# Extra expert groups interleaved phase by phase with fixed ones, on a ring of whole 1 MB weight matrices

### Which function is being tuned?

```python
hid = jax.nn.silu(jnp.einsum('bnd,edf->bnef', h, p['moe_w1'])) * jnp.einsum('bnd,edf->bnef', h, p['moe_w3'])
return jnp.einsum('bnef,efd->bnd', hid * gate.astype(h.dtype)[..., None], p['moe_w2'])
```

### What was edited?

The groups become phases: A (all of `w1`), B (all of `w3`), C (`w2`). Four fixed groups are hosts (1, 3, 5, 6); each has one extra group as a guest, and the phases of the two alternate: host A, guest A, host B, guest B, host C, guest C. The three places of 4 MB are a ring over all phases: phase k goes into place k mod 3 once phase k - 3 is done. An up phase now multiplies into one half of the accumulator bank (256 columns) over all eight tiles of the contraction. Fixed loads are whole matrices of 1 MB, and a guest's gathers are one per matrix (12 per group) where there were 20. The guest has buffers of its own for gathered tokens and scatter matrix. SyncE's and GpSimd's loops over the layers are unrolled, and SyncE waits at the start of layer 1 for each place's last phase where it waited for all of them at the end of the loop.

```diff
-ORDER = (0, 1, 8, 2, 9, 3, 10, 4, 11, 5, 6, 7)
+HOSTS = (1, 3, 5, 6)
+PHASES = []
+for n_ in range(STATIC):
+    PHASES += [(n_, PART_A)]
+    if guest(n_) is not None:
+        PHASES += [(guest(n_), PART_A)]
...
+PLACES = 3
...
-            with sp.Fori(0, L) as l:
+            for l in range(L):
                 def free(g):
                     if g >= RING:
                         sp.wait_ge(*unit_done.at(l, g - RING + 1))
-                        held(sp)
+                    elif l > 0:
+                        sp.wait_ge(*phase_done.at(l - 1, last_of_place(g // QUAD) + 1))
+                    held(sp)
...
-                    for w, name in enumerate(("moe_w1", "moe_w3")):
-                        sp.dma_start(into[:, w * 1024:(w + 1) * 1024],
-                                     a[name][l, e].rearrange("(p h j) n -> p h (j n)", p=P, h=2)[:, part, :]).then_inc(fixed_landed[part].sem, 16)
...
+                    g, part = PHASES[k]
+                    src = a[("moe_w1", "moe_w3", "moe_w2")[part]][l, QUAD * g + b]
+                    sp.dma_start(quarter(k, b), src.rearrange("(p j) n -> p (j n)", p=P)).then_inc(fixed_landed[k % PLACES].sem, 16)
...
+                for k in range(PLACES, len(PHASES)):
+                    if PHASES[k][0] < STATIC:
+                        sp.wait_ge(*phase_done.at(l, k - PLACES + 1))
+                        held(sp)
+                        for b in range(QUAD):
+                            fixed_load(k, b)
...
+                    pool.wait_ge(*phase_done.at(l, k - PLACES + 1))
+                    held(pool)
+                    for b in range(QUAD):
+                        col = QUAD * (g - STATIC) + b
+                        pool.indirect_dma_start(out=quarter(k, b), out_offset=None,
+                                                in_=a[("moe_w1", "moe_w3", "moe_w2")[part]].rearrange("l e (p j) n -> (l e p) (j n)", p=P),
...
-                    for jj in range(4):
+                    for j in range(KT):
                         for b in range(QUAD):
...
+                            ins = pe.matmul(U[spill][CAP * b:CAP * b + CAP, c0:c0 + FF], xg[spill][:, j, CAP * b:CAP * b + CAP],
+                                            quarter(k, b)[:, j * FF:j * FF + FF], start=(j == 0), stop=(j == KT - 1))
+                    ins.then_inc(phase_done.sem, 1)
...
+                for n in range(STATIC):
+                    earlier, now = guest(n - 1), guest(n)
                     up(n, PART_A)
+                    if now is not None:
+                        gather(now)
+                        turn_back(now)
                     if n > 0:
-                        scatter(n - 1)
+                        scatter(n - 1 if earlier is None else earlier)
+                    if now is not None:
+                        up(now, PART_A)
                     up(n, PART_B)
-                    if n + 1 < NG_ALL:
+                    if n + 1 < STATIC:
                         gather(n + 1)
+                    turn_hidden(n)
+                    if now is not None:
+                        up(now, PART_B)
+                    if n + 1 < STATIC:
+                        turn_back(n + 1)
                     down(n)
-                scatter(NG_ALL - 1)
+                    if now is not None:
+                        turn_hidden(now)
+                        scatter(n)
+                        down(now)
+                scatter(STATIC - 1)
```

More of the change, by code:

```diff
@@ L86, with guest, down_before, last_of_place @@
 COLS = NE + EXTRA
-ORDER = (0, 1, 8, 2, 9, 3, 10, 4, 11, 5, 6, 7)
-NG_ALL = len(ORDER)
-assert sorted(ORDER) == list(range(STATIC + SPILL))
+NG_ALL = STATIC + SPILL
 NOWHERE = 4096.0
+HOSTS = (1, 3, 5, 6)
+assert len(HOSTS) == SPILL and max(HOSTS) < STATIC - 1
 PART_A, PART_B, PART_C = range(3)
-PART_DMAS = (2 * QUAD, 2 * QUAD, QUAD)
+def guest(n):
+    return STATIC + HOSTS.index(n) if n in HOSTS else None
+PHASES = []
[3 more added lines that the diff above has]
+        PHASES += [(guest(n_), PART_A)]
+    PHASES += [(n_, PART_B)]
+    if guest(n_) is not None:
+        PHASES += [(guest(n_), PART_B)]
+    PHASES += [(n_, PART_C)]
+    if guest(n_) is not None:
+        PHASES += [(guest(n_), PART_C)]
+PLACES = 3
+GATHERS = [0]
+for n_ in range(STATIC - 1):
+    GATHERS += ([guest(n_)] if guest(n_) is not None else []) + [n_ + 1]
+BS = [g for g, part in PHASES if part == PART_B]
+CS = [g for g, part in PHASES if part == PART_C]
+assert len(PHASES) == 3 * NG_ALL and sorted(GATHERS) == list(range(NG_ALL))
+def down_before(g):
+    at = [n for n in range(STATIC) if (guest(n) == g if g >= STATIC else n + 1 == g)]
+    if not at:
+        return None
+    n = at[0]
+    if g < STATIC and (guest(n) is not None or n == 0):
+        return None
+    return guest(n - 1) if guest(n - 1) is not None else n - 1
+DOWN_BEFORE = [down_before(g_) for g_ in range(NG_ALL)]
+def last_of_place(place):
+    return max(k for k in range(len(PHASES)) if k % PLACES == place)
+def loads(place, until, fixed):
+    return sum(k % PLACES == place and (g < STATIC) == fixed for k, (g, part) in enumerate(PHASES[:until]))
 def win_at(u):
@@ L271, in build @@
         tok_hi, tok_lo = (sb(f"tok_{part}", [P, NS, KT, P], F32R) for part in ("hi", "lo"))
-        xg = sb("xg", [P, KT, P])
+        xg = [sb("xg", [P, KT, P]), xn[:, 0:4, :].rearrange("p k (i t) -> p (k i) t", t=P)]
         pick = sb("pick", [P, NS, P], F32R)
         gpick = sb("gpick", [P, NS, P])
-        back = [sb(f"back{i}", [P, T], F32R) for i in range(2)]
+        back = [sb(f"back{i}", [P, T], F32R) for i in range(4)]
         gslot = [sb(f"gslot{i}", [P, 2]) for i in range(2)]
@@ L295, in build @@
         name = sb("name", [P, 2, EXTRA])
-        rows = [sb(f"rows{i}", [P, EXTRA], U32) for i in range(3)]
+        rows = sb("rows", [P, EXTRA], U32)
         B = [ctx.enter_context(nc.psum_tensor(f"bank{i}", [P, 512], F32)) for i in range(8)]
@@ L323, in build @@
         unit_done = signal("unit_done", PRE)
[L324 to L327, removed]
+        fixed_landed = [signal(f"fixed_landed{i}", loads(i, len(PHASES), True) * QUAD * 16, 16) for i in range(PLACES)]
+        spill_landed = [signal(f"spill_landed{i}", loads(i, len(PHASES), False) * QUAD * 16) for i in range(PLACES)]
+        phase_done = signal("phase_done", len(PHASES), 16)
+        ada0_landed = [x.sem for x in fixed_landed + [phase_done]] + [sem(f"ada0_landed{i}") for i in range(4, 8)]
         act_chain = signal("act_chain", ACT_STEPS)
@@ L452, in build @@
         gpick_ready = signal("gpick_ready", NG_ALL)
-        xg_psum = signal("xg_psum", NG_ALL)
+        xg_psum = signal("xg_psum", 2 * NG_ALL)
+        y_half = signal("y_half", NG_ALL)
         back_psum = signal("back_psum", NG_ALL)
@@ L470, in build, with quarter, landed, nth @@
         block = ctx.enter_context(nc.Block())
-        def quarter(part, b):
-            u = QUAD * part + b
+        def quarter(k, b):
+            u = QUAD * (k % PLACES) + b
             return ring[:, u, :] if u < RING else ring2[:, u - RING, :]
[L477 to L485, removed]
+        def landed(k):
+            fixed = PHASES[k][0] < STATIC
+            place = k % PLACES
+            return (fixed_landed if fixed else spill_landed)[place], loads(place, k + 1, fixed) * QUAD * 16
+        def nth(order, g):
+            return order.index(g) + 1
         def ring_wait(eng, l, slot, k):
@@ L575, in _, with fixed_load @@
                     ada_unit(u)
[L577 to L582, removed]
-                    for w, name in enumerate(("moe_w1", "moe_w3")):
-                        sp.dma_start(into[:, w * 1024:(w + 1) * 1024],
-                                     a[name][l, e].rearrange("(p h j) n -> p h (j n)", p=P, h=2)[:, part, :]).then_inc(fixed_landed[part].sem, 16)
-                for part in range(3):
+                def fixed_load(k, b):
+                    g, part = PHASES[k]
+                    src = a[("moe_w1", "moe_w3", "moe_w2")[part]][l, QUAD * g + b]
+                    sp.dma_start(quarter(k, b), src.rearrange("(p j) n -> p (j n)", p=P)).then_inc(fixed_landed[k % PLACES].sem, 16)
+                for k in range(PLACES):
                     for b in range(QUAD):
-                        u = QUAD * part + b
+                        u = QUAD * k + b
                         if u < RING:
@@ L596, in _ @@
                         held(sp)
[L597 to L607, removed]
+                        fixed_load(k, b)
[4 more added lines that the diff above has]
+                        for b in range(QUAD):
+                            fixed_load(k, b)
+                    if k == 6 and l + 1 < L:
+                        for dst, src in vectors(l + 1):
                             sp.dma_start(dst, src).then_inc(vec_landed.sem, 16)
[L610 to L613, removed]
+            sp.wait_ge(*vec_landed.at(L - 1, 0))
         @block.gpsimd
@@ L626, in _ @@
                 pool.dma_start(dst, src).then_inc(par_landed.sem, 16)
```

(202 more changed lines are left out.)

34 lines of the change are left out of this document (15 added, 19 removed).

### What did one profiled run look like?

One profiled execution on the slowest core, in us unless ns is written; L12 is line 12 of the kernel. 1 busy time (PEld: TensorE's weight loads), 2 busy tenths in 40 slices (PEclk: granted clock), 3 DMA queues, 4 the chain that ended last, 5 costly groups with the idle time before them and its releaser, 6 DMA issues.

```text
span 1076.2 us, 17005 instructions
## 1 busy us (share of the span) xinstructions
PE 856.7 (80%) x6613; PEld 521.6 (48%) x6613; DVE 386.2 (36%) x731; ACT 250.8 (23%) x486; POOL 205.6 (19%) x223
## 2 busy tenths in 40 slices
PE   4699899968687797968449999996889879895755
PEld 3288567753243353433126965685434435342313
DVE  1439984354021121210035788626422112121003
ACT  2447144230000010100026632614101001010002
POOL 4000100030517244200000001003052724430000
PEclk9599899968799998988878998998888899898887
DMA  9945848699996959699962495669978596979981
GB/s 331 338 125 205 308 176 286 205 341 349 351 350 225 381 192 340 230 411 397 368 214 93 157 365 184 232 208 327 345 293 281 206 376 198 349 239 413 398 358 40
DMA packets 117097, 300.89 MB, mean 280 GB/s; under 512 B 32911, under 2 KB 58434, under 8 KB 108562
## 3 DMA queue, kind: packets, MB, share of 16 engines
q1 hardware_dynamic: 89180, 286.61, 72.6%
q0 software_dynamic: 25296, 11.55, 3.9%
q10 hardware_dynamic: 2534, 1.56, 0.5%
HBM read 392.51 MB, written 1.47 MB: 366 GB/s over the span
## 4 chain that ended last, share of the span: by engine, by line
PE 41%; DMA 29%; SPq 10%; DVE 7%; issue 6%; ACT 4%; POOL 2%; ACTq 0%; DVEq 0%; POOLq 0%
DMA ring<-in_moe_w 24%; PE bank L1331 8%; SPq L584 8%; PE bank L1001 7%; PE bank L1236 5%; PE bank L1350 5%; PE bank L944 3%; DMA ring<-in_moe_w,rows 3%; DMA ada<-in_ada_w 2%; PE bank L1312 2%; SPq L581 2%; PE bank L1123 1%; ACT hT L692 1%; DMA ring<-in_w_in 1%; PE bank L1147 1%
## 5 line engine op out<-in xcount | busy, mean ns | idle before, releaser
L1331 PE MATMUL bank<-ring,xg 128*32 128x512 f32 x1536 | 222.2, 732 | 99.9 <-DMA ring<-in_moe_w 98.7
L1331 PEld LDWEIGHTS bank<-ring,xg 128*32 128x32 f32 x1536 | 54.3, 131 | 246.5 <-issue 133.3
L668 POOL DMA_INDIRECT ring<-in_moe_w,rows x128 | 127.9, 999 | 234.2 <-PE bank L1331 199.6
L1350 PE MATMUL bank<-ring,hidT 128*32 128x512 f32 x768 | 100.9, 672 | 32.3 <-DMA ring<-in_moe_w 15.6
L1771 DVE SCALAR_TENSOR_TENSOR hid<-bank,gslot,act 128x256 f32<-128x256 f32 x24 | 16.3, 678 | 279.4 <-ACT act L892 279.4
L1312 PE MATMUL bank<-pick,tok_hi 128*128 128x128 f32 x384 | 94.3, 290 | 3.2 <-DVE pick L1714 3.2
L1312 PE MATMUL bank<-pick,tok_lo 128*128 128x128 f32 x384 | 93.1, 286 | 0.0
L1312 PEld LDWEIGHTS bank<-pick,tok_hi 128*128 128x128 f32 x384 | 78.0, 203 | 23.1 <-issue 19.6
L892 ACT ACTIVATE act<-bank 128x256 f32<-128x256 f32 x24 | 9.2, 384 | 337.0 <-PE bank L1331 337.0
L1787 DVE TENSOR_TENSOR y_lo<-bank,y_hi 128x512 fp32r<-128x512 f32 x48 | 30.9, 687 | 150.6 <-ACT y_hi L897 150.6
L1312 PEld LDWEIGHTS bank<-pick,tok_lo 128*128 128x128 f32 x384 | 78.2, 204 | 0.0
(11 more groups left out here) (325 smaller groups left out, 1255.3 us busy)
## 6 DMA issues: line engine op xcount, KB each, us to landing
ring<-in_moe_w SPq DMA_DIRECT2D x256, 512.0 KB, 14.2
ring<-in_moe_w SPq DMA_DIRECT2D x64, 1024.0 KB
ring<-in_ada_w SPq DMA_DIRECT2D x48, 1024.0 KB, 7.8
ring<-in_w_in SPq DMA_DIRECT2D x14, 1024.0 KB, 9.2
ada<-in_ada_w SPq DMA_DIRECT2D x8, 1024.0 KB, 24.5
ring<-in_w_out SPq DMA_DIRECT2D x8, 1024.0 KB, 8.5
ring<-in_moe_w,rows POOLq DMA_INDIRECT x160, 6.8
wuq<-in_mla_wuq POOLq DMA_DIRECT2D x3, 768.0 KB, 8.9
```

What stands on the lines that cost most here:

```text
L668: pool.indirect_dma_start(out=quarter(part, b)[:, w * 1024:(w + 1) * 1024], out_offset=None, in_=a[name].rearrange("l e (p h j) n -> (l e ...
L1331: ins = pe.matmul(U[n % 2][CAP * b:CAP * b + CAP, :].rearrange("p (w n) -> p w n", w=2), xg[:, 4 * part + jj, CAP * b:CAP * b + CAP], w, s ...
L1350: ins = pe.matmul(B[5 + i][CAP * b:CAP * b + CAP, :], hidT[:, m, CAP * b:CAP * b + CAP], w, start=(m == 0), stop=(m == 1))
```

### How long did it take before?

| what | value |
|---|---|
| time, median of 3 runs (lowest to highest) | 1075.41 us (1072.95 to 1083.3) |
| profiled execution, its own time | 1078.03 us |
| its span in the trace | 1076.2 us |
| TensorE (PE) matmuls busy | 856.7 us (80%) |
| VectorE, ScalarE, GpSimd busy | 386.2, 250.8, 205.6 us |
| bytes moved by the DMA queues | 300.89 MB, mean 280 GB/s |
| granted TensorE clock, mean | 0.88 of full speed |

### Did it help?

Faster: a run takes 6.1% less time than it did.

The kernel takes 1011.4 us (median), where the one before takes 1075.7 us in the same comparison: ratio 0.939, 95% interval 0.933 to 0.945, some 65 us less. One of the four runs of the kernel after took 1232.0 us at a granted clock of 0.63, in a slower state that the ratio leaves out. The profiled execution took 1012.18 us, its span in the trace 1010.3 us.

A forecast was written before the change was run, and what follows sets the result against it. The prediction saw expert pairs held up by transfers standing still, then bound by TensorE's 37.7 us. Eight pairs at 47 - 40 = 7 us save 56 us: 1075.4 - 56 is about 1019 us, range 985 to 1055 in 8 of 10 cases.

The forecast's parts named there:

- A pair of a fixed and an extra group wastes some 15 us because the transfers stand still as the extra group passes: Expert stage, old order: a pair costs 47 us, a lone fixed group about 31; transfers stand still during the extra group.
- the 47 us that the prediction uses elsewhere: Cost of one pair before the change, from the three pairs between the down projections of groups 1 and 4.
- After the change a 4 MB load is nearly always in flight, so alternating closes the gap: Expert stage: a fixed load is released after every guest phase, keeping 4 MB (10.5 us) nearly always in flight beside PE.
- A pair is then bound by TensorE's 37.7 us of busy time and takes about 40 us: Expert stage after the change: TensorE's 37.7 us, from a 46 us pair, plus a little waiting make about 40 us.
- Fewer issues and the earlier loads at the layer boundary are worth a few us: SyncE and the layer boundary: worth a few us at most, with nothing added to the sum for them.
- the rate in the last fixed groups, 400 GB/s: Expert stage: 12.6 MB at 400 GB/s take a lone fixed group's about 31 us; among pairs, about 298 GB/s.
- The guests' gathers just fit: Guest phases: four gathers at 1.0 us each and a landing of 8.7 us take 12.7 us, inside a third of 40.
- The sum, 7 us in each of eight pairs, 56 us: Both expert stages: eight pairs falling from 47 to 40 us save 56 us, taking 1075.4 to about 1019 us.
- The forecast slow path: Guest phases: gathers behind 4 MB loads take 16.5 us instead of 12.7, a host 50 us, the kernel about 1100 us.

### Why the time was right and the reasons only in part

The main cause: the expert stages are bound by the transfers of the fixed weights, and the change makes these transfers both faster and less interrupted. Three parts make up the 65 us. They go by the ratios, turned into time on 1075.7 us, because the kernel before took 1073.9 to 1078.4 us beside the different runs; each is known to some 9 us either way:

- **Whole 1 MB loads with 8 KB per partition instead of two with 4 KB: 25 to 27 us.** With half rows put back into the kernel after, it took 1034.0 us (ratio 0.964) instead of 1011.4 (0.939); in the old order, with the new form of the work (one matrix per phase, 12 gathers per extra group, up matmuls of 256 columns), half rows took 1058.2 (0.985) and whole ones 1036.1 (0.962). By the times themselves it is 22 to 23 us.
- **Alternating the phases, with the buffers and unrolled loops that go with it: 23 to 25 us.** With the new form of the work and whole rows, the kernel took 1036.1 us (ratio 0.962) in the old order, buffers and loops, and 1011.4 (0.939) with the alternating. With half rows in both, the ratio 0.985 became 0.964.
- **The rest of the new form (fewer gathers, 256-column matmuls, one matrix per phase): 16 us.** Whole matrices per place in the old order, but fetched in half rows, took 1058.2 us. Which of these makes it is open. With all gathers taken out of the kernel before, it fell by 12 us. The rate of the transfers in the 12 us behind a standstill may have a part in it, and hardly through the gathers: 312 GB/s in the kernel before, 325 without any gathers, 375 with half rows whose halves come one right after the other, 397 with whole rows.

Point by point, the prediction:

- **A pair of a fixed and an extra group wastes some 15 us because the transfers stand still as the extra group passes.** Right. In the trace before, the DMA engines moved 35 GB/s for 12 us in such a pair. (The 15 us are 46 less 31; with the 47 us that the prediction uses elsewhere it is 16.) With the extra groups reading an idle tile and no longer holding places, the old order took 978.2 us; with the places held it took 1065.4. That is 87 us for the holding alone. The groups hold their places almost for nothing: all gathers between 765 and 1000 us in layer 1 brought 0.05 MB.
- **After the change a 4 MB load is nearly always in flight, so alternating closes the gap.** Only in part; this step failed. In the ring of three places, where a phase may be loaded once the phase three before it is done, a host's phase C can be loaded only after the guest's phase A, which needs its own token gather first. About 7 us of standstill are left in a pair, as the first of these two windows of the kernel after shows (columns: busy us of PE, weight loads, DVE, ACT, POOL; granted clock; DMA share; GB/s):

```profile
894.00:901.00 7.00, 7.00 (x105) 5.25 (x108) 1.48 (x3) 0.45 (x2) 1.99 (x2) 1.00 0.06 10
901.00:913.00 12.00, 11.17 (x160) 7.96 (x152) 2.72 (x6) 1.81 (x5) 3.98 (x4) 1.00 0.93 354
```

- **A pair is then bound by TensorE's 37.7 us of busy time and takes about 40 us.** Near for a pair that stands beside another, wrong for the stage. From the down projection of host 5 to that of host 6 the kernel after takes 38.0 us, with TensorE busy for 34.9 of them at the full clock (window below) and waiting 2.8 us for weights. With the old order, the extra groups reading an idle tile and holding no place, TensorE needed 35.9 us for a pair at the full clock. The 37.7 us read from the old trace held matmuls at the lower clock behind waits. But the stage still waits 34.4 us for weights in layer 1, of which 2.7 lie in the same pair there. Half rows cost the kernel 27 us at once: of 18.2 us that they added in the two layers between the down projections of groups 0 and 7, only 2.1 fell in the two pairs from host 5 to host 6. A stage bound by TensorE would have absorbed slower loads.

```profile
434.56:472.60 38.04, 34.93 (x432) 22.70 (x433) 6.94 (x12) 5.24 (x12) 11.97 (x12) 1.00 0.85 326
```

- **Fewer issues and the earlier loads at the layer boundary are worth a few us.** For the boundary, right: it took 211.4 us before and 213.5 after. But the sum priced the loads' form at nothing: it took the rate in the last fixed groups, 400 GB/s, as what transfers do whenever they run. In the 12 us behind a standstill the kernel before moved 312 GB/s with the DMA engines busy for 0.96 of the time, and the old order with whole rows 397 GB/s.
- **The guests' gathers just fit.** Right here: 5.4 us of waits for them in layer 1 became none, and layer 0, where the first guest's gathers brought nearly 7.9 MB, has none either. With more owned blocks it is not shown.
- **The sum, 7 us in each of eight pairs, 56 us.** Measured 65. The number came out near by luck: alternating gave 23 to 25 us where all 56 were put down to it, and terms that were left out, the form of the loads (25 to 27 us) and the rest of the new form (16 us), made up for it. The forecast slow path, gathers landing in 16.5 us and holding each phase until a host takes 50 us, did not occur; its 16.5 us was worked out from no row.

### What carries over to other kernels?

When a trace shows a stage bound by transfers, read two things apart: the stretches in which nothing moves, and the rate in the stretches in which something does; a DMA share near 1 hides the second. Ask for each empty work item which buffer places it holds: here that cost 87 us, its gathers 12. And price a change of the loads' form even when the change is about the order; a run with the new form in the old order tells the two apart.

### What did the runs show of the hardware?

- With two loads of 64 partitions each for every fixed `w1` and `w3`, in place of one of 128, the expert stage of layer 1 moved 243 GB/s at a DMA share of 0.96; with one load of 128 it moved 335 GB/s at 0.84. By the Trainium skill ("SBUF — State Buffer", section "Can I just issue two DMAs to hit both halves?") two such loads do not add up to the rate of one over all partitions; the trace agrees.
- Half rows in two loads cost 13 to 18 GB/s of the rate while moving (398 to 385 in the old order, 389 to 371 in the new). Whether the row's length or the number of loads does it stays open.
- A wait for weights costs twice. Behind a wait of the kernel before, in which TensorE did nothing from 880 to 884 us, the granted clock was 0.50, its level of 1.2 GHz, and 32 up matmuls took 6.6 us (6.0 to 6.7 behind other waits); in an unbroken run, at 2.4 GHz, they took 3.4 us. Two windows (columns as above) and two pieces of the chain of waits:

```profile
880.00:884.00 4.00, 0.00 (x0) 0.00 (x0) 0.00 (x0) 0.00 (x0) 3.08 (x4) 0.92 1.04 412
884.00:888.00 4.00, 3.77 (x20) 1.00 (x24) 0.00 (x0) 0.00 (x0) 3.08 (x4) 0.50 1.02 410
```

```profile
884.23 6.57 PE bank L1331 x32
...
899.71 3.43 PE bank L1331 x32
```
